# A decoder layer on eight cores: another order of the loop's step on four engines

**Profile.** How to read it: one execution, slowest core, us unless ns; L and a number is a source line. 1 busy time by engine, 2 the same in 40 slices (tenths; PEclk the granted TensorE clock), 3 DMA queues, 4 the chain that set the end, 5 groups by cost and what they waited for, 6 DMA issues and landing times.

```text
span 444.4 us, 8584 instructions; the slowest of 8 cores (441.9 to 444.4 us)
## 1 busy us (share of the span) xinstructions
PE 406.7 (92%) x2528; PEld 204.0 (46%) x2528; DVE 313.2 (70%) x662; ACT 235.4 (53%) x311; POOL 225.4 (51%) x316
## 2 busy tenths in 40 slices
PE   3898896789899999999998999999999999999974
PEld 2443443344444445454554545454545454444531
DVE  1387899866876575757569777777777867566656
ACT  3545874768432655545462736455464737282542
POOL 0745076756433676767527264636354463826520
PEclk9899999899999999999999999999999999999999
DMA  7999988985326625147118636454432514100102
GB/s 205 311 309 319 325 230 232 317 268 184 142 108 201 182 44 171 32 122 140 49 35 274 194 117 189 121 166 132 130 119 64 174 46 148 47 2 14 58 0 95
DMA packets 30508, 66.83 MB, mean 150 GB/s; under 512 B 2944, under 2 KB 10112, under 8 KB 30464
## 3 DMA queue, kind: packets, MB, share of 16 engines
q1 hardware_dynamic: 28160, 64.20, 46.3%
q0 software_dynamic: 2304, 2.10, 3.0%
HBM read 54.75 MB, written 13.63 MB: 154 GB/s over the span
## 4 chain that ended last, share of the span: by engine, by line
PE 67%; DVE 10%; DMA 8%; issue 7%; POOL 5%; ACT 2%; SPq 0%; DVEq 0%; POOLq 0%; ACTq 0%
PE ps_z L533 32%; PE ps_g L662 11%; PE ps_g L641 8%; DMA s_xst<-w_in 3%; DMA s_stage<-w_out 2%; DMA s_x<-x 2%; DVE s_tmp L1224 2%; PE ps_g L674 2%; PE ps_t L648 1%; POOL s_kr L1579 1%; POOL s_vh L1588 1%; PE ps_z L507 1%; DVE s_ba L1332 1%; DMA s_pst<-pT 1%; PE ps_g L608 1%
## 5 line engine op out<-in xcount | busy, mean ns | idle before, releaser
L533 PE MATMUL ps_z<-s_win,s_xt 128*128 128x512 bf16 x672 | 156.8, 379 | 1.2 <-ACT s_ba L1024 0.5
L533 PEld LDWEIGHTS ps_z<-s_win,s_xt 128*128 128x128 bf16 x672 | 62.3, 98 | 73.7 <-issue 7.8
L641 PE MATMUL ps_g<-s_wout,s_xt 128*128 128x512 bf16 x240 | 56.0, 379 | 0.7 <-DVE s_ba L1322 0.7
L662 PE MATMUL ps_g<-s_wgate,s_xt 128*128 128x512 bf16 x224 | 50.6, 379 | 1.1 <-DVE s_ba L1322 1.1
L1024 ACT ACTIVATE s_ba<-ps_g 128x1024 f32<-128x1024 f32 x14 | 14.3, 1023 | 53.3 <-PE ps_g L662 50.4
L1579 POOL TENSOR_TENSOR s_kr<-s_tmp 128x512 bf16<-128x512 f32 x15 | 23.6, 1572 | 29.4 <-DVE s_tmp L1224 29.3
L507 PE MATMUL ps_z<-s_win,s_xt 128*128 128x512 bf16 x128 | 31.8, 394 | 5.4 <-ACT s_tmp L980 2.6
L662 PEld LDWEIGHTS ps_g<-s_wgate,s_xt 128*128 128x128 bf16 x224 | 21.9, 98 | 27.1 <-issue 1.3
L641 PEld LDWEIGHTS ps_g<-s_wout,s_xt 128*128 128x128 bf16 x240 | 22.2, 98 | 26.3 <-issue 1.1
L1008 ACT ACTIVATE s_xt<-ps_t 128x1024 bf16<-128x1024 bf16 x16 | 16.4, 1023 | 29.2 <-PE ps_t L627 29.2
L1594 POOL TENSOR_SCALAR s_stat<-s_stat 128x1 f32<-128x1 f32 x17 | 4.4, 261 | 51.8 <-DVE s_stat L1232 51.8
(11 more groups left out here) (218 smaller groups left out, 840.7 us busy)
## 6 DMA issues: line engine op xcount, KB each, us to landing
s_stage<-w_in SPq DMA_DIRECT2D x17, 512.0 KB, 11.3
s_x<-x SPq DMA_DIRECT2D x16, 512.0 KB, 5.9
yp<-s_x SPq DMA_DIRECT2D x14, 512.0 KB, 3.0
s_xst<-xT SPq DMA_DIRECT2D x13, 512.0 KB, 5.9
s_ba<-w_in SPq DMA_DIRECT2D x7, 512.0 KB, 10.9
s_ba<-w_out SPq DMA_DIRECT2D x6, 512.0 KB, 5.8
s_stage<-st SPq DMA_DIRECT2D x10, 256.0 KB, 4.7
ss_out<-s_stage SPq DMA_DIRECT2D x10, 256.0 KB, 5.9
```

Of the source, the lines that this page charges most:

```text
L533: m = e.matmul(out=Z[n % 2], lhsT=T[p].A[:, k, :], rhs=win[:, k, nb * 512:(nb + 1) * 512], start=(k == 0), stop=(k == 7))
L641: m = e.matmul(out=bank, lhsT=c.A[:, k, :], rhs=wout[:, k, n * 512:(n + 1) * 512], start=(k == 0), stop=(k == 7))
L662: m = e.matmul(out=pair[:, n * 512:(n + 1) * 512], lhsT=c.A[:, k, :], rhs=wgate[:, k, n * 512:(n + 1) * 512], start=(k == 0), stop=(k == 7))
```

**Timings so far.**

- median of 3 runs: 446.9 us
- profiled execution: 446.31 us
- its span, slowest core: 444.4 us (all cores 441.9 to 444.4)
- mean granted TensorE clock: 0.991 to 0.997 on the eight cores
- TensorE matmuls busy: 406.7 us, 92%
- VectorE busy: 313.2 us, 70%
- ScalarE busy: 235.4 us, 53%
- GpSimd busy: 225.4 us, 51%

**Computes.**

```python
h = rms_norm(x, norm_pre);  z = h @ w_in            # 1024 -> 3584
su, sv = gelu(z[:512]), gelu(z[512:1024]);  sg = z[1024:1536]
rq, rk, rv, rg = the four 512-wide rest
v = layer_norm(sv)
a_out = silu(sg) * su * (tril(w_s) mixed over the 128 positions of a chunk (v) + b_s)
q, k = rotary(rq), rotary(rk) * 128 ** -0.5
o, state = retention(q, k, rv, state)               # 4 heads of 128, decay per head
b_out = silu(rg) * group_norm(o) * ret_gn           # per head
mix = concat(a_out, b_out) @ w_out                  # 1024 -> 1024
x = x + rms_norm(mix, norm_post)
x = x + sigmoid(x @ w_ple_gate) * (p @ w_ple_proj)
```

**Modification.** No instruction of the computation is added or removed. On all four engines the order within a step changes, and ScalarE gets two activations of one element per step, `table`, which make it load the Gelu and the Silu table at these places.

- TensorE: z k follows z q, ahead of the gate product; z v stands where z k stood, ahead of the mixture's transposes; z sv stands where z v stood, ahead of the output product; state goes behind scores; z su takes the place of z sv, ahead of o. The wait for yg moves from ahead of state to ahead of scores.
- ScalarE: vb ahead of mixTa; the Gelu table and sva ahead of qkTa; sbf behind sua and the Silu table; sq of the next tile last.
- VectorE: rab of k behind rab of q; ln and, for prompt tiles, vx ahead of sc; S behind sc; x1 ahead of gn and ot.
- GpSimd: norm(p) in step p behind rot q instead of norm(p + 1) at the end of the step before; pT ahead of vh; lnrs ahead of rstd2; grs last.

```diff
--- before.py
+++ after.py
@@ -71,7 +71,7 @@
 
 SEMS = ("ident cf gln gpost pst xst vout spo sqA sqB "
         "xt z_q z_k z_v z_sv z_su z_rg z_sg qk sc u o sgu mixtr out x1tr gate ple qp us "
-        "xtA sq vb qkTa sva sua rga sga sbf mixTa sq2 x1Ta th castA "
+        "xtA sq tab vb qkTa sva sua rga sga sbf mixTa sq2 x1Ta th castA "
         "identb xtD rab bns ln svn vx scd S gns gagg ot bias mixa bt xs x1 yg y castD qm vm usd "
         "mh ms rstd rms e2 rot vh ve rs gve grs susg mixb ms2 rstd2 xTc pT dd qmz").split()
 
@@ -819,32 +819,32 @@
                 ups = updates(p)
                 if p == 5:
                     e.wait_ge(sem["th"], 3)
-                    z(p, "q")
+                z(p, "q")
+                z(p, "k")
+                if p == 5:
                     e.wait_ge(sem["yg"], 3)
-                else:
-                    z(p, "q")
                 gate(w, PAIR_A)
                 e.wait_ge(sem["ot"], u + 1)
                 sgu(u, G[4])
                 ple(w, PAIR_B)
-                z(p, "k")
+                z(p, "v")
                 mixtr(u)
                 if len(ups) > 0:
                     state_sample(ups[0])
-                z(p, "v")
+                z(p, "sv")
                 if len(ups) > 1:
                     state_sample(ups[1])
                 e.wait_ge(sem["th"], w + 1)
                 out_half(u, G[0], 0)
                 qktr(p)
-                e.wait_ge(sem["yg"], w + 1)
-                if not T[p].sample:
-                    state(p)
                 if len(ups) > 2:
                     state_sample(ups[2])
                 out_half(u, G[1], 1)
+                e.wait_ge(sem["yg"], w + 1)
                 scores(p, G[2])
-                z(p, "sv")
+                if not T[p].sample:
+                    state(p)
+                z(p, "su")
                 if T[p].sample:
                     e.wait_ge(sem["mixa"], u + 1)
                     q_states(0)
@@ -853,7 +853,6 @@
                         e.wait_ge(sem["usd"], ups[-1] + 1)
                     e.wait_ge(sem["mixa"], u + 1)
                     o(p, G[4])
-                z(p, "su")
                 z(p, "rg")
                 if T[p].sample:
                     q_states(1)
@@ -1002,6 +1001,12 @@
 
                 e.wait_ge(sem["S"], t + 1)
                 e.activation(out=Sbf[(t + 1) % 2][:], in_=Sst[:], func=AF.Copy).then_inc(sem["sbf"], 1)
+
+            def table(func, n):
+
+                if n > 0:
+                    e.wait_ge(sem["tab"], n)
+                e.activation(out=stat[4][:, 63:64], in_=cfs("ident")[:, 0:1], func=func).then_inc(sem["tab"], 1)
 
             def mixTa(p):
                 e.wait_ge(sem["mixtr"], p + 1)
@@ -1127,22 +1132,24 @@
             for p in range(5, LAST):
                 u, w = p - 1, p - 2
                 th(w, PAIR_A)
+                vb(p, zb(p, "v"))
                 mixTa(u)
-                vb(p, zb(p, "v"))
+                table(AF.Gelu_apprx_tanh, 2 * (p - 5))
+                sva(p, zb(p, "sv"))
                 qkTa(p)
+                sq2(u, PAIR_A)
+                sua(p, zb(p, "su"))
+                table(AF.Silu, 2 * (p - 5) + 1)
                 if not T[p].sample and T[p].t < NCH - 1:
                     sbf(T[p].t)
-                sq2(u, PAIR_A)
-                sva(p, zb(p, "sv"))
-                sua(p, zb(p, "su"))
-                sq(p + 1)
                 rga(p, zb(p, "rg"))
                 sga(p, zb(p, "sg"))
                 x1Ta(u)
+                sq(p + 1)
             p, u, w = LAST, LAST - 1, LAST - 2
             th(w, PAIR_A)
+            vb(p, zb(p, "v"))
             mixTa(u)
-            vb(p, zb(p, "v"))
             sva(p, zb(p, "sv"))
             sua(p, zb(p, "su"))
             rga(p, zb(p, "rg"))
@@ -1478,44 +1485,39 @@
                 u, w = p - 1, p - 2
                 ups = updates(p)
                 rab(p, "q", zb(p, "q"))
+                rab(p, "k", zb(p, "k"))
                 bias(u, G[4])
                 mixa(u, G[4])
                 if u == SPOS:
                     vm()
                 yg(w, PAIR_B)
-                rab(p, "k", zb(p, "k"))
                 if len(ups) > 0:
                     usd(ups[0])
                 y(w)
                 if len(ups) > 1:
                     usd(ups[1])
-                if not T[p].sample:
-                    S(p)
-                else:
+                ln(p)
+                if T[p].sample:
                     qm()
                 if len(ups) > 2:
                     usd(ups[2])
+                if not T[p].sample:
+                    vx(p)
                 sc(p, G[2])
+                if not T[p].sample:
+                    S(p)
+                x1(u, PAIR_A)
                 if T[p].sample:
-                    x1(u, PAIR_A)
-                    ln(p)
                     vx(p)
-                    gn(p, G[4])
-                else:
-                    gn(p, G[4])
-                    x1(u, PAIR_A)
-                    ln(p)
-                    ot(p, G[4])
-                    vx(p)
-                if T[p].sample:
-                    ot(p, G[4])
+                gn(p, G[4])
+                ot(p, G[4])
             p, u, w = LAST, LAST - 1, LAST - 2
             c = T[p]
             rab(p, "q", zb(p, "q"))
+            rab(p, "k", zb(p, "k"))
             bias(u, G[4])
             mixa(u, G[4])
             yg(w, PAIR_B)
-            rab(p, "k", zb(p, "k"))
             y(w)
             e.wait_ge(sem["qk"], p + 1)
             e.tensor_copy(out=c.QK, in_=PTv).then_inc(sem["qkTa"], 1)
@@ -1705,10 +1707,12 @@
                     susg(u)
                     mixb(u)
                 rot(p, "q")
+                if p > 5:
+                    norm(p)
+                rot(p, "k")
                 xTc(p + 1)
-                rot(p, "k")
+                pT(p + 1)
                 vh(p)
-                pT(p + 1)
 
                 if p == SPOS - 3:
                     for b in range(3):
@@ -1720,6 +1724,7 @@
                     e.wait_ge(d_y[4], 16)
                     for b in range(8, 12):
                         q_state(b)
+                lnrs(p)
                 rstd2(u)
                 if p == SPOS - 3:
                     for b in range(3, 5):
@@ -1734,17 +1739,12 @@
                 if p == SPOS - 1:
                     for b in range(12, 16):
                         q_state(b)
-                if T[p].sample:
-                    lnrs(p)
-                    grs(p)
-                else:
-                    grs(p)
-                    lnrs(p)
-                norm(p + 1)
+                grs(p)
             p, u = LAST, LAST - 1
             susg(u)
             mixb(u)
             rot(p, "q")
+            norm(p)
             rot(p, "k")
             vh(p)
             lnrs(p)
```

**Forecast.** TensorE, nearly always issuing, bounds the kernel, so only its pauses can be won: 1.9 (steps 5 to 7) + 1.7 (8, 9) + 1.6 (10 to 13) + 1.3 (14, 15) = 6.5 us, giving 440.3, range 438.3 to 444.2.

**Effect.** Change in run time: -1.5%.

The changed kernel takes 440.69 us (median of 4 runs, 439.57 to 441.1) against 446.71 for the kernel before on the same count of runs: ratio 0.985, 95% interval 0.983 to 0.987. Forecast were 440.3 us, range 438.3 to 444.2. The profiled execution took 439.57 us with a span of 438.0, against 446.31 and 444.4. The granted clock is the same (0.990 to 1.000 on the eight cores).

The account below looks back on a forecast made before the run.

Parts of the forecast that it names:

- The three pauses: TensorE in old plain steps: waits of 0.56 us for v_hat, 0.18 for sva, 0.20 for rga, together 0.94, all to go.
- Rival 2: 0.18 and 0.20 are TensorE's own, or x1 comes 0.35 later; half the gain, 443.6 us, chance 0.15.
- The floor of a plain step: TensorE's work alone in a step without state updates, unhindered: 22.35 us.
- Chain A: Mixture copy, Gelu load, sva, LayerNorm, vx, sc, S, x1; makes TensorE wait about 0.3 us, plain step 22.69.
- The slower rival: Table-load chain to x1 ends later, stalling TensorE at x1 transposes; one more load gives 449.3 us; chance 0.07.
- d: Extra lateness of the sva-to-x1 chain; beyond 1.0 us the change loses, one more table load being 1.28.
- the slack in steps with updates: Steps 10 to 13: 0.65 us by which the sva-to-x1 chain may slip before TensorE pays at the x1 transposes.
- A pause around the table load: By the skill page, 1.38 us of drain per table switch, kernel at 450.2; doubted, chance of the pause 0.03.
- a third load per step: ScalarE: more than two table loads a step was named a sign of being wrong; one more at sva gives 449.3.
- vm's wait in step 9: TensorE's wait for vm in step 9, 1.2 us, was to stay, as vm follows mixa as before.
- Step 8: Sample-tile step, with vx still behind x1 and no state stall: from 24.14 to 23.9 us.
- Step 15: Last loop step, without state updates, forecast as a plain step of 22.69 us.

Follow-up runs that it names:

- experiment 3: Kernel before with ScalarE's part alone: Gelu table loaded behind sq2, Silu table behind sua, sq of the next tile last; ratio 0.992 (443.2 us).
- experiment 2: Changed kernel with the Gelu table loaded right behind th instead of behind the copy of the mixture; ratio 0.981 (438.2 us).
- experiment 8: Changed kernel with the Gelu table right behind th and vm moved behind the sample tile's group norm in step 8; ratio to the kernel before 0.980 (437.7 us).
- experiment 6: Changed kernel with five more one-element activations between the Gelu load and sva; ratio to the kernel before 1.009 (450.6 us).
- experiment 1: Changed kernel without its two one-element table activations per step; ratio to the kernel before 0.995 (444.5 us).
- experiment 7: Changed kernel with the group norm's statistics ahead of x1 again for prompt tiles; ratio to the kernel before 1.028 (459.1 us).
- Experiment 5: Kernel before with the state product behind scores, S behind sc, both tables early, sbf behind the Silu table, sq last; k's z unmoved; ratio 0.986.

**Why the prediction came out right, and where it did not.**

- The sum: 6.5 us forecast, 6.74 measured by the loop, 6.4 by the span; the time 440.3 against 440.69. No group of steps is off by more than 0.3.
- The three pauses: read rightly as waits. v_hat's vanished (L558 above), the other two are shown by experiment 3. Rival 2, in its first form, is out.
- The floor of a plain step, 22.35: experiments 2 and 8 reach 22.34.
- Chain A: every station within 0.1 us, and experiments 2 and 6 show that it holds TensorE. What missed is where TensorE pays: the prediction put the pause before the x1 transposes and allowed o 0 to 0.15. o waited 0.21 and the transposes only 0.10. sc ended at 17.93 as counted, ahead of the 18.2 that was named as the sign for a waiting o; what was too small is the way from sc's end to o, 0.10 to 0.14 in the forecast and 0.26 here. The sum of 0.3 was right since both hang on the same chain.
- The slower rival was a real mechanism and nearly the right price, only d was small: 1.56 more on this chain makes the whole change lose (experiment 6). It is paid ahead of scores and o and not, as the rival has it, at the x1 transposes, and the slack in steps with updates was set too low (0.65 for about 1.0 in steps 11 and 12).
- A pause around the table load: the Trainium skill (ScalarE: Activation LUTs, "What ACT_TABLE_LOAD costs") has about 1.38 us of drain with each switch. The run after shows some 20 ns on either side of each of the 22 loads that a one-element activation brings in the loop; the trace does not agree, and the measurement decides. Nor was there a third load per step.
- vm's wait in step 9: forecast unchanged at 1.2, it fell to 0.8 (0.72 idle), since vm itself ran 0.4 faster. A gain not foreseen, and so luck. Step 8 came out at 24.09, 0.2 above the forecast: TensorE is busy for all of it, so the work was counted 0.2 too small; which product it is was not measured.
- Step 15: forecast 22.69, took 22.97. LayerNorm starts 0.46 after sva's end there, and 0.10 in all steps where VectorE was free:

```profile
384.05 0.69 DVE L1237 BATCH_NORM_STATS2 s_stat<-s_tmp 128x6 f32<-128x512 f32 x1 [2.69 <-ACT s_tmp L959]
```

  It is 0.44 to 0.46 in step 15 of experiments 1, 2, 6, 7 and 8 too, so it is no chance. A pause of the same size, 0.46 to 0.47, stands between two VectorE instructions in step 13 of the changed kernel, where slack hides it, and in the steps of experiments 6 and 7 named above. Its cause is open. On chain A it costs its full 0.35; in the kernel before, LayerNorm starts 3.08 after sva's end in any case.
- The prediction had v_hat early enough because POOL is free of the k rotation by then, besides the later place of the state product. Experiment 5 shows no wait for v_hat in plain steps with k's z left where it was, so the later place is enough. The forecast was right for the bundle, not for the weight of its parts.

**What to carry to other kernels.**

When one engine is the bound and runs its list in order, first compute its bare work per step and list each gap with the engine that ends it: only the gaps can be won. A wait moved away can come back through a third engine's list (state, S, sbf, table load, sva, rg), so move the load or the copy that stands in that list too. Put a table load by a one-element activation where that engine idles for something else, and then check the chain of the engine behind it, since a microsecond there can be paid in full however idle the engines are (experiment 6, plain steps).

**What the runs showed of the hardware.**

- A one-element activation takes 0.20 us; six that each wait for the one before take 1.68 (experiment 6).
- Where ScalarE waits for nothing, a load of 1.28 us begins some 20 ns after the end of the instruction before it, and the next instruction some 20 ns after its own end. In the kernel before, the load stands behind its activation's wait for TensorE (0.82 at L960) and so lengthens it.
- The same vm instructions take 2.51, 2.10 and 1.11 us in the kernel before, after and in experiment 8. What differs is what stands beside them: GpSimd's rotations and casts in the first two, little in experiment 8. Whether GpSimd is the cause was not tested.
- A cast of 0.69 us on VectorE took 1.74 on all eight cores where a GpSimd product of 128x512 had started 0.07 before it; started 0.3 before the product, the cast kept its 0.69 and the product took 1.52 instead of 1.26 (experiment 7).
- After the same 2.88 us in which TensorE stood, the granted clock fell for a few us on five cores (0.52 to 0.70 in the lowest window of 3 us) and stayed at 1.00 on three (experiment 7).
